# Attention over cached pages: scores on 32-column tiles, values on 64-column tiles, decay and mask as one float32r product

## What was changed

Queries keep 32 columns for each pair of heads instead of 64 for all, and the scores of the four pairs are written to four quarters of the PSUM partitions, so that S is 128 x 1032, half of its rows empty. Decay and mask are split into a high and a low float32r part and go into S first, with 128 stationary columns. The ring of turned keys has 8 units, and all 8 are turned before the scores begin. The values are multiplied in halves: 64 columns of probabilities against the 256 value columns of their four heads. The copies of the probabilities are shared by ScalarE and VectorE; the maximum and exponential of the next sequence are placed before the end of this one's values. Requests for pages stay with SP, in the same order.

```diff
-        kT = ph.sb("kT", [P, RING, HALF * P])
+        kT = ph.sb("kT", [P, NU, HALF * P])
...
             for i in seqs:
                 if i >= 2:
                     sp.wait_ge(k_turned, NU * (i - 1))
                 for g in range(NPG):
-                    load(kp[:, i % 2, g, :], pool_k, i * NPG + g, k_in[i % 2][g // HALF])
+                    load(sp, kp[:, i % 2, g, :], pool_k, i * NPG + g, k_in[i % 2][g // HALF])
                 if i >= 2:
                     sp.wait_ge(valued, i - 1)
                 for g in range(NPG):
-                    load(vp[:, i % 2, g, :], pool_v, i * NPG + g, v_in[i % 2])
-                sp.dma_start(vn[:, i % 2, :], fv[SEQ + i * TS:SEQ + (i + 1) * TS, :]).then_inc(v_in[i % 2], 16)
+                    load(sp, vp[:, i % 2, g, :], pool_v, i * NPG + g, v_in[i % 2])
+                if i < 2:
+                    sp.wait_ge(consts, 4)
+                sp.dma_start(vn[:TS, i % 2, :], fv[SEQ + i * TS:SEQ + (i + 1) * TS, :]).then_inc(vn_in[i % 2], 16)
...
-            def score(i, u):
-
-                n, c, m = i * NU + u, u // 4, u % 4
-                if u == 0 and i:
+            def quad(m):
+                return slice(m * QUAD, (m + 1) * QUAD)
+
+            def scores(i):
+
+                if i:
                     pe.wait_ge(expd, i)
-                pe.wait_ge(k_copied, n + 1)
-                pe.matmul(S[:, c * 512:(c + 1) * 512], qx[:, i, m, :], kT[:, n % RING, :], start=(m == 0), stop=False)\
-                    .then_inc(k_used, 1)
-
-            def decay(i):
-
-                lhsT = spread[:, i * H:(i + 1) * H, :].rearrange("p h t -> p (h t)")
+                    pe.wait_ge(p_dve, i)
+                if i >= 2:
+                    pe.wait_ge(mixed_in, i - 1)
+                lhsT = spread[:NF_ROWS, i].rearrange("p m x t -> p (m x t)")
+                segs = [slice(0, 512), slice(512, PAST), slice(PAST, NK)]
+                for cols in segs:
+                    pe.matmul(S[:, cols], lhsT, Fh[:, cols], start=True, stop=False)
+                    pe.matmul(S[:, cols], lhsT, Fl[:, cols], start=False, stop=False)
                 for c in range(2):
-                    pe.matmul(S[:, c * 512:(c + 1) * 512], lhsT, F[:, c * 512:(c + 1) * 512], start=False, stop=True)
+                    pe.wait_ge(k_copied, i * NU + 4 * c + 4)
+                    for m in range(4):
+                        pe.matmul(S[quad(m), segs[c]], qx[:, i, m, :], kT[:, 4 * c + m, :], start=False, stop=True)
                 for m in range(4):
-                    pe.matmul(S[:, PAST:], qx[:, i, m, :], kTs[:, m, i * TS:(i + 1) * TS], start=(m == 0), stop=False)
-                pe.matmul(S[:, PAST:], ident[:HQ, :HQ], causal[:], start=False, stop=False)
-                pe.matmul(S[:, PAST:], lhsT, F[:, PAST:], start=False, stop=True).then_inc(scored, 1)
+                    mm = pe.matmul(S[quad(m), segs[2]], qx[:, i, m, :], kTs[:, m, i * TS:(i + 1) * TS], start=False, stop=True)
+                mm.then_inc(scored, 1)
...
-                for g in range(NPG):
-                    pe.matmul(O, pT[:, g, :], vp[:, i % 2, g, :], start=(g == 0), stop=False)
-                pe.matmul(O, pT[:TS, NPG, :], vn[:, i % 2, :], start=False, stop=True).then_inc(valued, 1)
+                for g in range(NPG + 1):
+                    v = vn[:, i % 2, :] if g == NPG else vp[:, i % 2, g, :]
+                    for j in range(2):
+                        rows = slice(j * HQ, (j + 1) * HQ)
+                        mm = pe.matmul(O[rows], pT[:, g, rows], v[:, j * 256:(j + 1) * 256], start=(g == 0),
+                                       stop=(g == NPG))
+                mm.then_inc(valued, 1)
...
-                for m in range(4):
-                    mm = pe.matmul(RED[:, m, i * TS:(i + 1) * TS], om[:, m * P:(m + 1) * P], onehot[:], start=True,
-                                   stop=True)
+                pe.wait_ge(p_dve, min(i + 2, NB))
+                for a in range(2):
+                    mm = pe.matmul(RED[:, i % 2, a].rearrange("p j t -> p (j t)"), om[:, a, :],
+                                   onehot2.rearrange("p j t -> p (j t)"), start=True, stop=True)
                 mm.then_inc(collected, 1)
...
             for i in seqs:
                 nxt = i + 1 < NB
                 if nxt:
-                    for u in range(3):
-                        turn_keys(i + 1, u)
+                    turn_keys(i + 1, range(0, 3))
                 turn_probs(i)
                 if nxt:
-                    for u in range(2):
-                        score(i + 1, u)
-                        turn_keys(i + 1, u + 3)
-                values(i)
+                    turn_keys(i + 1, range(3, 6))
+                if i:
+                    collect(i - 1)
                 if nxt:
-                    for u in range(2, 5):
-                        score(i + 1, u)
-                        turn_keys(i + 1, u + 3)
-                collect(i)
-                if nxt:
-                    for u in range(5, 8):
-                        score(i + 1, u)
-                    decay(i + 1)
+                    turn_keys(i + 1, range(6, NU))
+                    scores(i + 1)
+                values(i)
+            collect(NB - 1)
```

More of the change, by code:

```diff
@@ L1774, in fox_sample @@
 def fox_sample(nc, C, qTs, kTs, lfs, sgs, fv, pool_k, pool_v, table, lp, l_in, mixT, back):
-    HQ = H * TS
-    NK = PAST + TS
+    HQ, QUAD = H * TS, 32
+    NK, NF_ROWS = PAST + TS, NB * H + TS
     NU, RING, HALF = 8, 3, NPG // 2
@@ L1782, in fox_sample @@
         vp = ph.sb("vp", [P, 2, NPG, FOX_W])
-        vn = ph.sb("vn", [TS, 2, FOX_W])
-        qx = ph.sb("qx", [P, NB, 4, HQ])
+        vn = ph.sb("vn", [P, 2, FOX_W])
+        qx = ph.sb("qx", [P, NB, 4, QUAD])
         lnx = ph.sb("lnx", [NS, NB, H])
-        kT = ph.sb("kT", [P, RING, HALF * P])
+        kT = ph.sb("kT", [P, NU, HALF * P])
         ones_row = ph.sb("ones_row", [NB * H, PAST])
-        onehot, causal = ph.sb("onehot", [HQ, TS]), ph.sb("causal", [HQ, TS])
-        spread = ph.sb("spread", [NB * H, NB * H, TS])
+        onehot, onehot2 = ph.sb("onehot", [P, TS]), ph.sb("onehot2", [P, 2, TS])
@@ L1790, in fox_sample @@
+        later = ph.sb("later", [P, TS])
+        spread = ph.sb("spread", [P, NB, 4, 4, TS], F32R)
         F = ph.sb("F", [NB * H, NK])
[L1791 to L1795, removed]
+        Fh, Fl = (ph.sb(n, [NF_ROWS, NK], F32R) for n in ("Fh", "Fl"))
+        pr = ph.sb("pr", [P, NK])
+        mx, rs, ri = (ph.sb(n, [P, 1]) for n in ("mx", "rs", "ri"))
@@ L1796, in fox_sample @@
+        pT = ph.sb("pT", [P, NPG + 1, P])
+        own = ph.sb("own", [P, 4, 2, DH])
+        headmask = ph.sb("headmask", [P, 2, 2, DH])
+        om = ph.sb("om", [P, 2, P])
         sgT = ph.sb("sgT", [P, 4, NS])
         PS = ph.ps("PS", [P, 8, 512])
[L1798 to L1801, removed]
+        S = PS[:, 0:3, :].rearrange("p c x -> p (c x)")[:, :NK]
@@ L1802, in fox_sample, with page @@
+        RED = PS[:, 2, 16:80].rearrange("p (b a j t) -> p b a j t", b=2, a=2, j=2)
+        LN = PS[:NB * H, 2, 80:80 + TS]
+        PN = PS[:TS, 2, P:2 * P]
+        GT = PS[:, 2, 256:512].rearrange("p (m t) -> p m t", m=4)
+        O = PS[:, 3, 0:256]
+        def page(g):
+            if g < 4:
+                return PS[:, 4, g * P:(g + 1) * P]
+            return PS[:, 2 if g >= 6 else 3, 256 + g % 2 * P:256 + (g % 2 + 1) * P]
         k_in = [[ph.sem(f"k_in{b}{c}") for c in range(2)] for b in range(2)]
@@ L1803, in fox_sample @@
         v_in = [ph.sem(f"v_in{b}") for b in range(2)]
-        (consts, qx_done, lnx_done, gate_turned, gate_copied, k_turned, k_copied, k_used, l_turned,
-         scanned, spread_done, masks_done, scored, maxed, expd, p_turned, p_copied, valued, masked, collected, returned, inverted) = (
+        vn_in = [ph.sem(f"vn_in{b}") for b in range(2)]
+        (consts, qx_done, lnx_done, gate_turned, gate_copied, k_turned, k_copied, l_turned, scanned, split, split_low,
+         spread_done, masks_done, scored, maxed, expd, p_turned, p_act, p_dve, valued, masked, collected, mixed_in,
+         returned, inverted) = (
@@ L1806, in fox_sample @@
              ph.sem(s) for s in (
-             "consts", "qx_done", "lnx_done", "gate_turned", "gate_copied", "k_turned", "k_copied",
-             "k_used", "l_turned", "scanned", "spread_done", "masks_done", "scored", "maxed", "expd", "p_turned",
-             "p_copied", "valued", "masked", "collected", "returned", "inverted"))
+             "consts", "qx_done", "lnx_done", "gate_turned", "gate_copied", "k_turned", "k_copied", "l_turned",
+             "scanned", "split", "split_low", "spread_done", "masks_done", "scored", "maxed", "expd", "p_turned",
@@ L1810, in fox_sample @@
+             "p_act", "p_dve", "valued", "masked", "collected", "mixed_in", "returned", "inverted"))
         block = ph.block()
@@ L1812, in fox_sample, with load @@
         seqs = range(NB)
+        def load(eng, dst, pool, n, sem):
```

(194 more changed lines are left out.)

## The computation

```python
def fox_attend_sample(q, k, v, logf, pool_k, pool_v, pool_lf, page_table):
    B, T, H, Dh = q.shape
    k_past = pool_k[page_table].reshape(B, -1, H, Dh)
    v_past = pool_v[page_table].reshape(B, -1, H, Dh)
    lf_past = pool_lf[page_table].reshape(B, -1, H)
    P = k_past.shape[1]
    k_all = jnp.concatenate([k_past.astype(k.dtype), k], axis=1)
    v_all = jnp.concatenate([v_past.astype(v.dtype), v], axis=1)
    Fk = jnp.cumsum(jnp.concatenate([lf_past.astype(F32), logf], axis=1), axis=1).transpose(0, 2, 1)
    Fq = Fk[..., P:]
    s = jnp.einsum('bqhd,bkhd->bhqk', q, k_all, preferred_element_type=F32) * (Dh ** -0.5)
    s = s + Fq[..., :, None] - Fk[..., None, :]
    mask = jnp.arange(P + T)[None, :] <= (P + jnp.arange(T))[:, None]
    p = jax.nn.softmax(jnp.where(mask, s, -jnp.inf), axis=-1)
    return jnp.einsum('bhqk,bkhd->bqhd', p.astype(v_all.dtype), v_all)
```

## Baseline

| what | us |
|---|---|
| time, median of 3 runs (lowest, highest) | 4409.99 (4400.55, 4411.2) |
| profiled execution, span | 4404.7 |
| TensorE busy in the whole span | 3821.6 (87%) |
| first request of a page in the stage | 1282.45 |
| product of values and head mask on VectorE, in two sequences that follow each other, begins at | 1408.60 and 1435.09 |
| TensorE busy in 1409 to 1435 | 24.14 of 26.00 |
| granted TensorE clock in 1280 to 1306, and in 1409 to 1435 | 0.74, and 1.00 |
| products of probabilities that gather a head's columns (collect), one sequence | 1.05 |

### Profiler output for the unedited kernel

The page is one execution under the profiler, slowest core; times in us unless marked ns, Lnnn a source line. Parts: engine busy times, 40 slices in busy tenths (PEclk is TensorE's granted clock), DMA queues, the critical chain, the costliest instruction groups (busy, mean ns, idle before and its releaser), DMA issues. The chain is left out here.

```text
span 4404.7 us, 64310 instructions
## 1 busy us (share of the span) xinstructions
PE 3821.6 (87%) x23677; PEld 3541.5 (80%) x23677; DVE 2293.8 (52%) x4030; ACT 1032.3 (23%) x1880; POOL 1271.3 (29%) x965
## 2 busy tenths in 40 slices
PE   8997688766779879999999799876896879999997
PEld 8997477744553479999999699766785879999996
DVE  3254778435630225656565566316764266565654
ACT  2000333136752211111111222103451021111112
POOL 4221233232210133323233133214442233333331
PEclk9999788767889899999999899887887989999998
DMA  5244211022026211111110132222223121111111
GB/s 176 82 154 165 73 45 27 6 81 62 13 81 211 77 36 55 47 39 48 38 52 24 26 99 88 75 83 59 63 52 87 48 67 34 52 35 56 33 43 49
DMA packets 376392, 290.74 MB, mean 66 GB/s; under 512 B 100815, under 2 KB 338703, under 8 KB 375877
## 3 DMA queue, kind: packets, MB, share of 16 engines
q1 hardware_dynamic: 328168, 231.28, 18.1%
q10 hardware_dynamic: 48060, 57.33, 3.8%
HBM read 216.46 MB, written 74.06 MB: 66 GB/s over the span
## 5 line engine op out<-in xcount | busy, mean ns | idle before, releaser
L982 PE MATMUL fup_acc<-ffn_high,fup_wh 128*128 128x364 f32 (+1 forms) x2112 | 699.2, 331 | 48.8 <-POOL fup_wl L906 28.3
L983 PE MATMUL fup_acc<-ffn_low,fup_wh 128*128 128x364 f32 (+1 forms) x2112 | 698.3, 331 | 0.0
L984 PE MATMUL fup_acc<-ffn_high,fup_wl 128*128 128x364 f32 (+1 forms) x2112 | 696.2, 330 | 0.0
L982 PEld LDWEIGHTS fup_acc<-ffn_high,fup_wh 128*128 128x128 f32 x2112 | 400.3, 190 | 50.9 <-POOL fup_wl L906 27.1
L1163 DVE TENSOR_TENSOR trunk_xT<-fup_dn,trunk_xT 128x364 f32<-128x364 f32 x528 | 282.5, 535 | 255.1 <-PE fup_dn L1014 255.1
L984 PEld LDWEIGHTS fup_acc<-ffn_high,fup_wl 128*128 128x128 f32 x2112 | 400.6, 190 | 0.0
L983 PEld LDWEIGHTS fup_acc<-ffn_low,fup_wh 128*128 128x128 f32 x2112 | 400.4, 190 | 0.0
L1012 PE MATMUL fup_dn<-fup_gh,fup_dh 128*128 128x364 f32 (+1 forms) x1056 | 347.3, 329 | 0.0
L1013 PE MATMUL fup_dn<-fup_gl,fup_dh 128*128 128x364 f32 (+1 forms) x1056 | 346.3, 328 | 0.0
L1014 PE MATMUL fup_dn<-fup_gh,fup_dl 128*128 128x364 f32 (+1 forms) x1056 | 345.8, 327 | 0.0
L335 PE MATMUL p_acc<-p_wh,even_in_high 128*128 128x296 f32 (+1 forms) x936 | 281.7, 301 | 10.2 <-DVE even_in_low L374 7.5
(11 more groups left out here) (761 smaller groups left out, 8723.1 us busy)
## 6 DMA issues: line engine op xcount, KB each, us to landing
fup_ws<-in_ffn_w_up SPq DMA_DIRECT2D x88, 512.0 KB, 3.8
fup_ds<-in_ffn_w_down SPq DMA_DIRECT2D x22, 1024.0 KB, 5.8
fs_kp<-in_cache_fox_k SPq DMA_DIRECT2D x64, 256.0 KB, 2.9
fs_vp<-in_cache_fox_v SPq DMA_DIRECT2D x64, 256.0 KB
ev<-p_o ACTq DMA_DIRECT2D x104, 148.0 KB, 1.8
p_ws<-in_ev_w_in SPq DMA_DIRECT2D x12, 1184.0 KB, 7.1
qkv<-gqkv_conv ACTq DMA_DIRECT2D x24, 544.0 KB, 2.7
gqkv_ws<-in_od_w_in SPq DMA_DIRECT2D x24, 512.0 KB, 4.1
```

Of the source, the lines that this page charges most:

```text
L982: pe.matmul(ps, wh[:, b, k], xh[:, k, c0:c0 + w_], start=(k == 0), stop=False)
L983: pe.matmul(ps, wh[:, b, k], xl[:, k, c0:c0 + w_], start=False, stop=False)
L984: mm = pe.matmul(ps, wl[:, b, k], xh[:, k, c0:c0 + w_], start=False, stop=(k == KD - 1))
```

## On the chip

Run time went down by 1.8%.

| | us |
|---|---|
| before, median of 4 runs (lowest, highest) | 4410.59 (4400.55, 4414.05) |
| changed, median of 4 runs (lowest, highest) | 4331.52 (4327.5, 4333.51) |
| ratio, 95% interval | 0.9824 (0.9806 to 0.9841) |
| profiled execution, span | 4331.1 |

The change makes the kernel faster by 1.8%. In the two profiled executions the difference is 73.6 us, and it lies in the stage: from the first page request to the last product with the gate (VectorE's) it took 234.9 us before (1282.45 to 1517.34) and takes 161.8 us now (1287.28 to 1449.11). What lies outside the stage adds up to 4169.8 and 4169.3 us. The other 5 us between the medians are within the spread of single runs.

What follows compares the result with a forecast made beforehand. SP's page requests were to bound the sample part: eight times 18.43 us from 1282.45, plus 9 us, ends it at 1439 instead of 1517.34, 78 us less. Predicted 4332 us, 8 in 10 between 4322 and 4356.

Steps and rivals of the forecast that it cites:

- TensorE bound the stage before: Attention's sample part: TensorE sets the old kernel's pace, busy 24.14 of 26 us, a sequence every 26.5 us.
- Without overlap some 22 us a sequence and 4376 us: Sample part, if products in different column tiles did not overlap: some 22 us a sequence, about 34 us saved in all.
- the wait for the exponentials: TensorE's idle time in each old sequence, 1.86 us, which the change was to take away or hide.
- 1.8 us of decay: Saving a sequence in TensorE's decay work, from one float32r product in place of fp32.
- half of the collect products: Saving of 0.5 us a sequence on TensorE, as half of these products go.
- Tiles overlap: Scores and values on TensorE: products in different column tiles run in parallel; chance put at 0.8.
- an overlap of two: Scores and values lose 3.7 and 4.0 us more a sequence; TensorE then needs some 14.5 us.
- A drain at each switch between tiles, the way to 4447 us: Rival on TensorE: scores take 9.5, values 14 us, a sequence about 31 us; slower overall was given 0.04.
- SP sets the pace: Sample part: SP's page requests become the bound, eight sequences at 18.43 us, from 1282.45 to 1429.9.
- The end of the stage, 9 us after SP's last request: Landing, last values, mask, collect and gate add an estimated 9 us after 1429.9, ending the stage at 1439.
- The clock: TensorE will idle between pages, so its granted clock may fall; it was 0.74 in the stage's first stretch.

## Afterwards

### Why the prediction held, and which of its steps did not

**The main cause.** The kernel went from 4410.6 to 4331.5 us because TensorE, which set the pace of attention's sample part with 26.5 us a sequence, now needs some 14 us, and the pace passed to SP, whose requests for a sequence's 16 pages take 18.65 us. In the profiled executions the stage shrank from 234.9 to 161.8 us, 73.1 of the 73.6 us by which the spans differ. With the overlap of tiles undone and the rest of the change kept, a sequence took 21.00 us and the kernel 4362.3 us: about 44 us of the 73 come from the new order and the smaller sum of work, about 29 from the overlap.

**TensorE bound the stage before: right.** It was busy for 24.14 of 26 us, and SP's queue waited 43.6 us for it to give buffers of pages back.

**Without overlap some 22 us a sequence and 4376 us: mis-sized by about a quarter.** The kernel with full-width score products and values tile by tile took 21.00 us a sequence and 4362.3 us. The forecast took off the wait for the exponentials (1.9 us), 1.8 us of decay and half of the collect products (0.5 us), 34 us over the stage; that kernel's stage is 44 us shorter than the old one's. From start to start, the wait went (1.9 us) and collect fell by 0.6 us, as reckoned. Decay, new keys and mask fell by only 0.7 us (2.75 to 2.04): each stretch of columns takes two float32r products, the high and the low part, not one, and the new keys' products take 0.9 us at 128 columns instead of 0.6. Left out were the turns of the keys (4.5 to 3.5 us), the scores (7.7 to 6.9; the forecast had 7.4, but a product by itself took 1.0 us and not 0.93) and the values (8.0 to 7.1), against 0.3 us more for the turns of the probabilities.

**Tiles overlap: right, and by more than was assumed.** The forecast put the odds at 0.8 and reckoned with an overlap of two, that is 14.5 us of TensorE a sequence. All four score tiles run at once: 16 records in 1.92 us, where without overlap they took 7.11 us; the values took about 4.1 us, where they took 8.0 before and 7.1 tile by tile. TensorE so needs 12.1 us at full clock, seen where page numbers were fixed in the program. The Trainium skill, TensorEngine Tiling (Array Packing), Key Properties, says that tiles operate independently and can run matmuls in parallel. This case's trace agrees, with 1.92 against 7.11 us.

**A drain at each switch between tiles, the way to 4447 us: it did not come.** The rival had the records run one after another at their whole length; they overlap. (Its terms add up to 30.4 us a sequence and some 4441 us, not 31 and 4447.) The first 32-column record starts at 1376.76, while the 128-column product before it started at 1376.58 and lasted 0.25 us; the first 64-column record follows the last 32-column ones as closely (1378.65 after 1378.50 and 0.22 us). The Trainium skill, TensorEngine Tiling (Array Packing), Key Properties, says that changing the tiling mode, not just the tile, drains the engine. No gap shows in the records at these two changes of mode; their ends are modelled, so a short drain is not excluded.

**SP sets the pace: right.** Eight sequences at 18.43 us were forecast; SP took 18.65, mostly since some requests were longer while a copy of 4352 KB came back that ScalarE's queue had asked for (a set of eight took 9.40 us there, 8.0 at the beginning of the stage). With page numbers fixed, a page cost SP 0.46 us instead of 1.0, the pages came at 328 instead of 230 GB/s, and the kernel took 4298.2 us; so in steady sequences it is the requests, with the read of the page number in them, and not the transfers that set the pace. Without overlap the same edit changed nothing (4360.9 against 4362.3 us).

**The end of the stage, 9 us after SP's last request: mis-sized, it is 12.8 us.** The estimate listed landing, the last values, mask, collect and gate. In fact TensorE's order decides: the transfers had ended by about 1438 us, and the last values began at 1442.16. The values of the last sequence but one come ahead of the turns of the last one's probabilities. Those turns wait for the product of values and head mask in between (0.68 us idle), and behind them TensorE waits for the copies of the turned probabilities (1.12 us). The last values took 5.08 us instead of 3.67. With SP's requests 1.6 us longer in all and the end 3.8 us longer, the stage is 73 us shorter, not 78. That the predicted 4332 meets the median of 4331.5 so closely is luck: the two medians lie 79 us apart, the two profiled spans 73.6.

**The clock.** It was forecast that the granted clock may fall; it did, to 0.82 to 0.91 in steady sequences, against 1.00 with page numbers fixed, where TensorE had hardly a pause. After 4.59 us without keys TensorE ran at 0.50, the lower of its two levels (1.2 of 2.4 GHz). In steady sequences this cost nothing, as SP waited for TensorE only 0.5 us in all. The last values began at 0.50 too, for about 2.7 us; at half the rate that is an estimated 1.35 us, about the 1.4 us that they took longer. The two pauses ahead of them do not explain it alone: with page numbers fixed the same two pauses (0.68 and 1.13 us) stood there, and the values took 3.67 us. What let the clock fall there is open.

**Open.** Whether the float32r decay is worth anything by itself is not settled: with one fp32 product instead the kernel took 4335.4 us, 3.9 us more, with intervals that overlap. SP waited for TensorE only 0.3 us in that run, so in this kernel it can matter only where the stage begins and ends. The overlap without the new order was not run; how the 73 us divide is known only in the order in which the parts were taken away here.

### What to carry to other kernels

Before shortening the engine that sets the pace, look for a stretch in which the next one ran without waiting; its distance there (18.4 us here, in the first two sequences) is the floor of the new pace, whatever the first engine gains. Work it out to the end: what follows the last request goes by the order of the queues, not by when the data has landed. And measure two suspected bounds in all four combinations: an edit that is worth 0.7% beside one change and nothing beside the other names the bound that was in force.

### What the runs showed of the hardware

- Four 128x32 tiles in fp32 overlap almost fully: eight products of 512 columns took 1.92 us against 7.11 us at full width. With two 128x64 tiles 18 products of 256 columns took about 4.1 us taken in turn, against 7.1 us tile by tile.
- Neighbours in the queue need not be of different tiles: with two products (four records) of one tile in a row the scores still took 1.94 us; with nine in a row the values took 7.2 us and overlapped only where the tile changes.
- A request whose page number is read from a table cost SP 1.0 us where nothing held it up, one with a fixed number 0.46 us, for the same 256 KB.
